# Pairing the four diagonal key tiles of an attention pass as 0 with 3 and 1 with 2

## What was changed

The first diagonal unit now holds key tiles 0 and 3 (512 and 128 columns), the second 1 and 2 (384 and 256). Both have 640 columns. The values of the first unit are then 5 matmuls (4 and 1) in place of 7, those of the second 5 (3 and 2) in place of 3. Only the tile order within a pass and the places of the columns in PSUM and PT change; the number of instructions of each kind does not. The number of PT buffers is still three, now under a name.

```diff
+def pair(t, kp):
+    if kp < 2 * t:
+        return [(2 * kp, 0, 0), (2 * kp + 1, 0, 512)]
+    if kp == 2 * t:
+        return [(4 * t, 0, 0), (4 * t + 3, 384, 128)]
+    return [(4 * t + 1, 128, 0), (4 * t + 2, 256, 256)]
...
                     def scores(U):
...
-                        i = 2 * kp - 4 * t
-                        lo = 128 * i if i >= 0 else 0
-                        for e in range(2):
-                            kt = 2 * kp + e
-                            if e == 0 or i < 0:
-                                out, first = bank(b + e, lo), lo
-                            else:
-                                out, first = bank(b + 1, 0, 384 - lo), lo + 128
-                            m = pe.matmul(out, lhsT=KT[:, head, 128 * kt:128 * kt + 128], rhs=QZ[c][:, head, first:512],
+                        i = kp - 2 * t
+                        for kt, first, at in pair(t, kp):
+                            m = pe.matmul(PS[:, 512 * b + at + first:512 * b + at + 512], lhsT=KT[:, head, 128 * kt:128 * kt + 128], rhs=QZ[c][:, head, first:512],
                                           start=True, stop=i < 0 or mask_after(t))
                         if i >= 0 and not mask_after(t):
-                            for out in (bank(b, lo, lo + 128), bank(b + 1, 0, 128)):
+                            for out in (bank(b, 128 * i, 128 * i + 128), bank(b + 1, 0, 128)):
...
                     def values(U, v):
...
-                        for e in range(2):
-                            kt = 2 * kp + e
-                            early = 128 * (kt - 4 * t) if e and i >= 0 else 0
-                            for q in range(max(0, kt - 4 * t), 4):
-                                at = 512 * e + 128 * q - early
+                        for kt, first, at in pair(t, kp):
+                            for q in range(first // 128, 4):
...
                     def exps(U, v, made):
...
-                        i = 2 * kp - 4 * t
-                        lo = 128 * i if i >= 0 else 0
+                        lo, hi = [(0, 640), (128, 768)][kp - 2 * t] if kp >= 2 * t else (0, 1024)
...
-                        hi = 896 - lo if i >= 0 else 1024
...
                     def mask(p, kp):
-                        lo = 128 * (2 * kp - 4 * t)
+                        lo = 128 * (kp - 2 * t)
                         both = PT[v % NPT][:, lo:lo + 1024 - 2 * lo].rearrange("p (a b) -> p a b", a=2)[:, :, 0:128]
```

More of the change, by code:

```diff
@@ L24 @@
 NRING = 5
+NPT = 3
 NSQ = 6
@@ L657, in largest @@
                         pe.wait_ge(proj_sq.sem, proj_sq.at(T, m))
-                        squares = PT[m // 2 % 3][:, 512 * (m % 2):512 * (m % 2) + 512]
+                        squares = PT[m // 2 % NPT][:, 512 * (m % 2):512 * (m % 2) + 512]
                     if m >= 2:
@@ L749, in values @@
                                 pe.wait_ge(vcp_v.sem, vcp_v.at(T, 15))
-                        for e in range(2):
-                            kt = 2 * kp + e
-                            early = 128 * (kt - 4 * t) if e and i >= 0 else 0
-                            for q in range(max(0, kt - 4 * t), 4):
-                                at = 512 * e + 128 * q - early
+                        for kt, first, at in pair(t, kp):
+                            for q in range(first // 128, 4):
                                 m = pe.matmul(bank(bo + q // 2, 129 * (q % 2), 129 * (q % 2) + 129),
-                                              lhsT=PT[v % 3][:, at:at + 128], rhs=Vb[:, kt, head, 0:129],
-                                              start=kt == 0 and q % 2 == 0, stop=kt == 4 * t + q, skip_group_check=True)
+                                              lhsT=PT[v % NPT][:, at + 128 * q:at + 128 * q + 128], rhs=Vb[:, kt, head, 0:129],
+                                              start=kt == 0 and q % 2 == 0, stop=kt == 4 * t + min(q, 2), skip_group_check=True)
                         m.then_inc(pv_mm.sem, pv_mm.one(T, p, kp))
@@ L975, in projections @@
                         src = KT[:, j, 512 * t:512 * t + 512] if m < 8 else bank(m % 4)
-                        act.activation(out=PT[m // 2 % 3][:, 512 * (m % 2):512 * (m % 2) + 512], in_=src, func=AF.Square).then_inc(
+                        act.activation(out=PT[m // 2 % NPT][:, 512 * (m % 2):512 * (m % 2) + 512], in_=src, func=AF.Square).then_inc(
                             proj_sq.sem, proj_sq.one(T, m))
@@ L1014, in exps @@
                             act.wait_ge(pv_mm.sem, pv_mm.at(T, made[v - 3][0], made[v - 3][1]))
-                        hi = 896 - lo if i >= 0 else 1024
-                        act.activation(out=PT[v % 3][:, lo:hi], in_=PS[:, 1024 * (U % 2) + lo:1024 * (U % 2) + hi], func=AF.Exp, bias=kq2[:, 16 + p // 2:17 + p // 2], scale=SM_SCALE).then_inc(
+                        act.activation(out=PT[v % NPT][:, lo:hi], in_=PS[:, 1024 * (U % 2) + lo:1024 * (U % 2) + hi], func=AF.Exp, bias=kq2[:, 16 + p // 2:17 + p // 2], scale=SM_SCALE).then_inc(
                             expo.sem, expo.one(T, p, kp))
@@ L1670, in mask @@
                     def mask(p, kp):
-                        lo = 128 * (2 * kp - 4 * t)
+                        lo = 128 * (kp - 2 * t)
                         v = keys.index((p, kp))
-                        both = PT[v % 3][:, lo:lo + 1024 - 2 * lo].rearrange("p (a b) -> p a b", a=2)[:, :, 0:128]
+                        both = PT[v % NPT][:, lo:lo + 1024 - 2 * lo].rearrange("p (a b) -> p a b", a=2)[:, :, 0:128]
                         pool.wait_ge(expo.sem, expo.at(T, p, kp))
```

## What the kernel has to compute

```python
# 8 heads, two maps (c = 0, 1) per head with 64-wide queries and keys, one 128-wide value
s = jnp.einsum('bqchd,bkchd->bchqk', qi, k).astype(jnp.float32) * sm_scale
mask = kpos[None, :] <= qpos[:, None]
s = jnp.where(mask, s, jnp.finfo(jnp.float32).min)
p = jax.nn.softmax(s, axis=-1)
attn = p[:, 0] - lam_full * p[:, 1]
return jnp.einsum('bhqk,bkhe->bqhe', attn.astype(v.dtype), v)
```

## The kernel as it stood

| what | before |
|---|---|
| time, median of 3 runs | 3231.9 us (3231.89 to 3233.23) |
| the profiled execution's own time | 3232.07 us |
| its span, slowest core | 3230.5 us (others from 3223.3) |
| TensorE matmul busy | 3014.8 us, 93% of the span |
| ScalarE busy | 1637.3 us, 51% |
| GpSimd busy | 1160.2 us, 36% |
| exponentials, 640 of them | 591.9 us busy, 150.7 us idle of ScalarE ahead of them |
| value matmuls, 4352 | 353.4 us busy, 28.8 us idle of TensorE ahead of them |
| score matmuls, 1280 | 340.3 us busy, 38.1 us idle of TensorE ahead of them |

### Its profile

How to read it: one execution, slowest core, us unless ns; L and a number is a source line. 1 busy time by engine, 2 the same in 40 slices (tenths; PEclk the granted TensorE clock), 3 DMA queues, 4 the chain that set the end, 5 groups by cost and what they waited for, 6 DMA issues and landing times.

```text
span 3230.5 us, 51638 instructions; the slowest of 8 cores (3223.3 to 3230.5 us)
## 1 busy us (share of the span) xinstructions
PE 3014.8 (93%) x17728; PEld 1529.7 (47%) x17728; DVE 1963.0 (61%) x2729; ACT 1637.3 (51%) x2117; POOL 1160.2 (36%) x1157
## 2 busy tenths in 40 slices
PE   3999999989889899999999999999899989999997
PEld 0444444556555544444344444446555555444443
DVE  6796783665442357469757858737563424663971
ACT  3452441456766955355346325414567488352542
POOL 7363340332132234146526524314223232340631
PEclk9999999999999999999999999999999999999998
DMA  6444353643323045455437434454442500553634
GB/s 143 72 79 73 59 91 59 105 73 56 64 40 60 2 73 92 69 119 107 82 76 154 74 67 78 82 87 81 73 73 34 85 2 14 93 91 59 124 60 97
DMA packets 72747, 244.17 MB, mean 76 GB/s; under 512 B 8080, under 2 KB 8720, under 8 KB 72496
## 3 DMA queue, kind: packets, MB, share of 16 engines
q0 software_dynamic: 53776, 206.95, 38.3%
q1 hardware_dynamic: 17568, 31.81, 3.3%
q10 hardware_dynamic: 1152, 2.10, 0.2%
HBM read 430.85 MB, written 16.78 MB: 139 GB/s over the span
## 4 chain that ended last, share of the span: by engine, by line
PE 71%; DVE 11%; ACT 7%; issue 6%; POOL 2%; DMA 1%; DVEq 0%; ACTq 0%; SPq 0%; POOLq 0%
PE PS L495 31%; PE PS L540 17%; DVE arena L1093 7%; PE PS L724 5%; ACT arena L1016 5%; PE PS L755 5%; PE PS L467 3%; PE PS L608 3%; PE PS L645 2%; PE PS L680 2%; PE PS L397 1%; PE PS L690 1%; POOL arena L1676 1%; DVE xTs L1093 1%; ACT arena L903 1%
## 5 line engine op out<-in xcount | busy, mean ns | idle before, releaser
L495 PE MATMUL PS<-H,ring 128*128 128x512 bf16 x5632 | 1229.8, 380 | 28.3 <-DVE arena L1093 25.7
L1093 DVE SCALAR_TENSOR_TENSOR arena<-PS,vecs,arena 128x1023 f32<-128x1023 f32 x704 | 890.8, 1278 | 201.5 <-ACT uh L906 121.6
L495 PEld LDWEIGHTS PS<-H,ring 128*128 128x128 bf16 x5632 | 549.3, 98 | 700.4 <-issue 48.4
L903 ACT ACTIVATE arena<-PS,vecs 128x1024 f32<-128x1024 f32 x352 | 423.3, 1203 | 526.8 <-PE PS L495 525.6
L1016 ACT ACTIVATE arena<-PS,kq 128x1024 bf16<-128x1024 f32 (+2 forms) x640 | 591.9, 985 | 150.7 <-PE PS L724 79.6
L1618 POOL TENSOR_TENSOR arena<-arena 128x1024 bf16<-128x1024 f32 x176 | 416.3, 2365 | 596.9 <-ACT arena L889 596.3
L540 PE MATMUL PS<-arena 128*128 128x512 bf16 x2816 | 622.2, 379 | 6.2 <-DMA arena<-wdn 3.8
L540 PEld LDWEIGHTS PS<-arena 128*128 128x128 bf16 x2816 | 275.2, 98 | 339.8 <-issue 9.8
L755 PE MATMUL PS<-arena 128*128 128x129 bf16 x4352 | 353.4, 221 | 28.8 <-POOL arena L1676 17.4
L724 PE MATMUL PS<-arena 128*128 128x512 bf16 (+3 forms) x1280 | 340.3, 348 | 38.1 <-ACT arena L1016 25.2
L755 PEld LDWEIGHTS PS<-arena 128*128 128x128 bf16 x4352 | 286.6, 98 | 151.8 <-issue 75.5
(11 more groups left out here) (122 smaller groups left out, 2527.1 us busy)
## 6 DMA issues: line engine op xcount, KB each, us to landing
ring<-wup POOLq DMA_DIRECT2D x176, 512.0 KB, 5.4
arena<-wdn POOLq DMA_DIRECT2D x64, 704.0 KB, 6.5
xTs<-xT SPq DMA_DIRECT2D x64, 256.0 KB, 8.9
ring<-wk POOLq DMA_DIRECT2D x32, 512.0 KB, 5.4
ring<-wq POOLq DMA_DIRECT2D x32, 512.0 KB, 5.4
ring<-wv POOLq DMA_DIRECT2D x32, 512.0 KB, 6.4
ring<-wo POOLq DMA_DIRECT2D x32, 512.0 KB, 5.8
outT<-xTs SPq DMA_DIRECT2D x56, 256.0 KB, 4.1
```

Source lines behind the costliest of these rows:

```text
L495: m = pe.matmul(bank(2 * p + half), lhsT=w[:, kc, 128 * part:128 * part + 128], rhs=H[half][:, kc, :], start=kc == 0, stop=kc == 7)
L903: act.activation(out=y, in_=PS[:, 1024 * p:1024 * p + 1024], func=AF.Identity, bias=vcol(C_CB + l * 44 + ch), scale=vcol(C_CW + (l * 3 + 2 ...
L1093: return dve.scalar_tensor_tensor(out=out, in0=in0, scalar=scalar, in1=in1, op0=op0, op1=op1)
```

## On the chip

The edit hardly moved the run time (-0.35%).

| | before | changed |
|---|---|---|
| time, median of 8 runs | 3232.17 us | 3221.72 us |
| ratio, with its 95% interval | | 0.9965 [0.9954, 0.9977] |
| span of the profiled execution, slowest core | 3230.5 us | 3217.0 us |

The ratio is 11.3 us of 3232 (7.4 to 14.9): faster by about a third of a per cent.

What follows compares the result with a forecast made beforehand. It took waits for the first diagonal exponential, on TensorE's or ScalarE's chain within attention, as the bound: 8 us (block 1), 6.5 (block 3) and 4.5 (block 2) sum to 19 us, giving 3213 us, range 3204 to 3227.

Steps and rivals of the forecast that it cites:

- The length: First diagonal exponential, 896 to 640 columns: 1.00 us becomes 0.78, so it ends 0.22 us sooner.
- Block 0, no gain: Block 0: two diagonal units and a fill in every pass, TensorE packed without gaps, so nothing was expected.
- Block 1, 0.2 to 0.28 us in 32 passes, 8 us: Block 1: TensorE's 0.28 us wait for the first diagonal exponential, ahead of the next pass's scores, nearly vanishes; 8 us.
- Block 3, 0.2 us in 32 passes, 6.5 us: Block 3: ScalarE sets the pace; its idle time per pass falls from 0.42 us to some 0.2; 6.5 us.
- Block 2, 0.14 us in 32 passes, 4.5 us: Block 2: same wait, but the fill stands behind the second mask and five values; 0.14 us a pass, 4.5 us.
- The sum: Whole kernel: gains in blocks 1, 2 and 3 add to 19 us, nearly all on TensorE's or ScalarE's chain within attention.
- The other side: Masks set the pace; second unit's two more values cost 0.11 us in 64 passes, 7 us: 3239 us; slower, chance 0.04.

## Afterwards

### Why the prediction was right, and where its sizes were off

The attention runs in four blocks of 512 queries, each of 16 passes, in two sequences. A pass ends on two diagonal units; in blocks 0 to 2 a fill, other projections' matmuls on TensorE, follows most passes. Block times are the shortest of 8 cores and 2 sequences. In block 1 of the changed kernel the cases lie between 96.1 and 98.2 us.

**The main cause.** The kernel became faster (3232.17 to 3221.72 us, ratio 0.9965 [0.9954, 0.9977]) because the first diagonal exponential of each pass became shorter, 1.006 us to 0.796, and the next pass's first scores and, in block 3, its values' mask wait for its end. With the new pairing and this one exponential put back to 896 columns the ratio was 0.9994 [0.9982, 1.0006]: the gain was gone as a whole (parts of it stayed in blocks 1 and 3, and the longer second unit took as much elsewhere). With the old pairing and only this exponential cut to 640 columns (and the other lengthened from 384 to 640) it was 0.9942 [0.9906, 0.9977].

**The length.** The prediction had the first exponential end 0.22 us sooner, from a straight line between two durations. It was 0.21 (1.006 to 0.796), as the 384 columns take 0.582 in the mean and not the shortest 0.568 that the line was drawn from. The sum of the two exponentials was unchanged, 1.588 and 1.592.

**Block 0, no gain.** Right in kind: the median pass stayed at 3.30 us. The block grew by 0.2 us (56.2 to 56.4). Its passes changed both ways: the first took 0.3 us less, the second, fifth and ninth 0.2 more. Why was not followed up.

**Block 1, 0.2 to 0.28 us in 32 passes, 8 us.** The wait was there and vanished, and most passes give 0.20 us (5.11 to 4.91). The other 0.08 of the 0.28 came back as a wait of the next pass's second scores for the second diagonal exponential. Part of the wait was filled in another way than forecast: with the new pairing and the first exponential put back to 896 columns such a pass still took 5.00 us, as 256 score columns had moved into the wait. The number of passes was mis-sized: three give 0.10 or less, one becomes 0.14 longer, and the first varies by more than 1 us among the cores, before and after. Measured were 2.3 us a sequence, 4.6 in both. Why those few passes differ was not followed up.

**Block 3, 0.2 us in 32 passes, 6.5 us.** Too small. A pass went from 8.13 to 7.81 us, 0.32 less, 9 us in both sequences. The exponential's part was 0.21 (8.02 with it put back to 896 columns, against 7.81), as forecast. The missing 0.11 was a path the prediction did not count: TensorE makes the next pass's second scores behind the first diagonal unit's values, which are five matmuls in place of seven, and ScalarE waits for those scores too.

**Block 2, 0.14 us in 32 passes, 4.5 us.** This is the step that failed most: measured were 0.9 us a sequence, and 0.7 of that was lost again on the way to block 3 (53.0 to 53.7 us), so 0.4 us in both. That 0.7 goes with a small VectorE instruction held up by GpSimd, which the prediction did not count (the last section). The prediction named the path (the fill stands behind the second mask and five values) but took too little for it. The second diagonal exponential now ends 1.63 us behind the first one's start, before 1.48, because its scores have 640 columns and come after the first exponential is over; its mask and values follow. The common pass gave 0.09 us (7.44 to 7.35). Three passes in each sequence, in which TensorE already waited 0.42 us for VectorE and now waits 0.49, gave 0.02 or less, and two others 0.03 or nothing. With the second mask left out of the changed kernel block 2 fell from 118.0 to 114.7 us: the common pass gained 0.12 and those three 0.62 to 0.66 each.

**The sum.** 19 us was forecast, 13.5 us in the spans and 11.3 (7.4 to 14.9) in the timed runs were measured. Block 1 (3.4 us too much) and block 2 (4 too much) make the difference, block 0 lost 0.4, and block 3 took back 2.5. The range held the time, partly by luck, since the miss in block 3 went against the other two.

**The other side.** The slower case, masks setting the pace and 0.11 us lost in each of 64 passes, did not come: in block 3 leaving the second mask out changed nothing (133.7 us both). In block 2 the second unit's values did stand behind the second mask, and with this the forecast gain of 0.14 us a pass shrank to 0.09, but no pass of block 2 became slower than before by the median.

### What to carry to other kernels

When two unequal pieces go through a pipeline with two buffers, and the end of the longer one holds the next round's first work, splitting the sum more evenly can gain time even though no work goes away; here 0.21 us less in the first diagonal exponential went with 0.09 to 0.32 us less in the common passes of blocks 1 to 3. Look next at what stands behind the piece that grew: here it had slack in block 3, where no fill follows, and little in block 2. An exactly even split need not be the best one: tiles 0 with 2 and 1 with 3 (768 and 512 columns) gave 0.9958 [0.9941, 0.9976], which cannot be told from the 0.9965 of 640 and 640. Count the passes that have the wait, not all passes, and look at the block's end, where the last second exponential ends 0.15 us later.

### What the runs showed of the hardware that was not expected

A VectorE instruction on 4 columns can last as long as a GpSimd instruction beside it. It multiplies a 128x4 buffer in SBUF by a column also in SBUF. At the end of block 2, kernel before (core 3), then changed (core 4):

```profile
2531.44 0.16 DVE L1408 TENSOR_TENSOR arena<-arena,vec 128x4 f32<-128x4 f32 x1
2531.47 1.04 POOL L1710 TENSOR_TENSOR sqs<-arena 128x512 bf16<-128x512 bf16 x1
2531.78 1.13 DVE L1093 SCALAR_TENSOR_TENSOR arena<-PS,arena 128x128 bf16<-128x128 f32 x4 [0.17 <-DVE arena L1408]
```
```profile
2521.28 1.04 POOL L1710 TENSOR_TENSOR sqs<-arena 128x512 bf16<-128x512 bf16 x1
2521.38 0.96 DVE L1408 TENSOR_TENSOR arena<-arena,vec 128x4 f32<-128x4 f32 x1
2522.51 0.35 DVE L1093 SCALAR_TENSOR_TENSOR arena<-PS,arena 128x128 bf16<-128x128 f32 x1 [0.17 <-DVE arena L1408]
```

Started 0.10 us behind GpSimd's instruction it ends with it (2522.34 against 2522.32). Started 0.03 us ahead it takes 0.16 us here, but that lead is no safe one: of the 16 cases of the kernel before, all with this lead and all with an earlier GpSimd instruction still running for 0.06 us, 11 took 0.16 us and 5 took 1.08, as this one (core 7):

```profile
951.70 1.08 DVE L1408 TENSOR_TENSOR arena<-arena,vec 128x4 f32<-128x4 f32 x1
951.73 1.03 POOL L1710 TENSOR_TENSOR sqs<-arena 128x512 bf16<-128x512 bf16 x1
```

Those 11 are the cases in which the way from block 2 to 3 took 53.0 us, and those 5 the ones of 54.0 or more. After the change the instruction starts 0.10 us later in the pass and takes 0.96 us in all 16 cases, and the way takes 53.7 or more in all. So the 0.7 us between blocks 2 and 3 goes with this instruction case by case, within one kernel too, though no run changed it alone. Inside block 2 of the changed kernel (core 4) the same pair ends in an idle TensorE:

```profile
2475.17 1.04 POOL L1710 TENSOR_TENSOR sqs<-arena 128x512 bf16<-128x512 bf16 x1
2475.27 0.96 DVE L1408 TENSOR_TENSOR arena<-arena,vec 128x4 f32<-128x4 f32 x1
...
2476.40 1.13 DVE L1093 SCALAR_TENSOR_TENSOR arena<-PS,arena 128x128 bf16<-128x128 f32 x4 [0.17 <-DVE arena L1408]
...
2477.68 0.61 PE L757 MATMUL PS<-arena 128*128 128x129 bf16 x8 [0.49 <-DVE arena L1093]
```

The values of the next pass wait until VectorE has emptied their PSUM bank. Of its 64 instances in each core 18 to 20 are stretched beyond 0.3 us before the change, by 13 to 15 us in all over 0.16 each, and 20 with the change, by 15 us; with the second diagonal mask left out of the changed kernel (3207.5 us, 14 below it) it is 9, by 4.5 us. Every stretched one had a GpSimd instruction running at its start and ended 0.01 to 0.03 us behind one. Three of them stand ahead of the three passes of block 2 in which TensorE waits for VectorE: with the second mask left out they take 0.16 to 0.26 us in place of 0.61 to 0.96, TensorE no longer waits, and the passes are 0.62 to 0.66 us shorter. In both sequences that is 3.9 us, the other passes of block 2 give 2.7 and the way into block 3 gives 1.6: 8.2 of the 14 us. The rest was not traced.

The Trainium skill ("SBUF — State Buffer", Who interferes with whom) says that a VectorE instruction with two SBUF inputs contends with a GpSimd instruction that reads SBUF, and that the order of issue decides who is blocked. The traces agree where GpSimd's instruction had started 0.09 us or more ahead, as ahead of every stretched one in the changed kernel; in the 16 cases above, with VectorE 0.03 us ahead, 5 were held up all the same, and the starts do not tell them from the other 11.
